# Threading the front of an mLSTM block with the tail of its S5 neighbour, with the convolution placed beside the projection and smaller score tiles

### What does this kernel compute?

```python
u_s, x_m, z_m, g_s, g_m = split(rmsnorm(h) @ w_in, [512, 1536, 2560, 3584])
# S5 branch
y = gelu(scan(u_s) @ c + d * u_s)
y = y * sigmoid(y @ w_glu + b_glu)
y_s = y @ w_ssm_out
# mLSTM branch
xc = silu(causal_conv4(x_m) + conv_b)
q, k, v = blockdiag(xc, wq), blockdiag(xc, wk), blockdiag(x_m, wv)   # 4x4 blocks
gates = concat(q, k, v) @ w_if + b_if       # 4 heads: log_i and log_f
# per head: D = exp(decay) where causal, s = (q k^T / 16) * D
h_m = (s @ v) / max(|sum s|, exp(-m))
h_m = sigmoid(z_m) * h_m
h_m = h_m * rsqrt(mean(h_m^2) + eps) * norm_g + skip * xc
y_m = h_m @ w_ml_out
h = h + (sigmoid(g_s) * y_s + sigmoid(g_m) * y_m) @ w_out
```

### What was edited?

The mLSTM front no longer follows the S5 tail but is mixed with it, and the barrier between the two is gone. The convolution is done during the projection: ScalarE makes the four scaled taps of a chunk and GpSimd adds them between the low parts of the packets; the block diagonals follow there on GpSimd, and the sigmoids are taken eight tiles at a time. k is copied out by VectorE, q by ScalarE. The key rows of the heads are cut as 128, 128 and 16 instead of 16, 128 and 128, which gives 256 + 144 + 16 = 416 columns in one PSUM bank, with two such banks. The order of the heads' steps changes on all three engines. Most `keep_warm` calls of the stage go, and the last goes from 40 to 12 matmuls. The core of the diff (deleted lines that the listing above shows are mostly left out):

```diff
+            c = n - CONV_AT
+            if 0 <= c < DC:
+                act.wait_ge(k.dve_emptied, tiles.base[0] + 4 + c + 1)
+                if c >= 4:
+                    act.wait_ge(k.ml_conv, c - 3)
+                act.activation(k.xc[:, c, :], k.xm[:, c, 0:TOK], ACT.Identity, bias=sm["conv_b"][:, c:c + 1],
+                               scale=cw[:, c, 0:1])
+                for j in range(1, 4):
+                    i = act.activation(k.taps[:, c % 4, j - 1, :], k.xm[:, c, j:j + TOK], ACT.Copy, scale=cw[:, c, j:j + 1])
+                i.then_inc(k.ml_tap, 1)
+            if n in SIGMOIDS_AT:
+                lo = SIGMOIDS_AT[n]
+                act.wait_ge(k.dve_emptied, tiles.base[0] + 12 + lo + DC)
+                s = k.sig[:, lo:lo + DC, :]
+                act.activation(s, s, ACT.Sigmoid).then_inc(k.sig_made, 1)
+            c = 2 * (n - SILU_AT)
+            if 0 <= c < DC:
+                for i in range(c, c + 2):
+                    act.wait_ge(k.ml_conv, i + 1)
+                    act.activation(k.xc[:, i, :], k.xc[:, i, :], ACT.Silu).then_inc(k.ml_xc, 1)
+        act.preload_act_table(ACT.Gelu_apprx_tanh)
...
-        keep_warm(k, pe, 28, 3)
         cu(S5_C - 1)
-        keep_warm(k, pe, 30, 3)
...
-        keep_warm(k, pe, 32)
...
-    all_end(k, block)
...
+        def tap(c, j):
+            return pool.tensor_tensor(k.xc[:, c, :], k.xc[:, c, :], k.taps[:, c % 4, j - 1, :], ALU.add)
+        def first_taps(c):
+            pool.wait_ge(k.ml_tap, c + 2)
+            k.pool(tap(c, 1))
+            k.pool(tap(c + 1, 1))
+            k.pool.settle(pool)
+            k.pool(tap(c, 2))
+        def last_taps(c):
+            k.pool(tap(c + 1, 2))
+            k.pool.settle(pool)
+            tap(c, 3).then_inc(k.ml_conv, 1)
+            tap(c + 1, 3).then_inc(k.ml_conv, 1)
...
+        steps = [lambda c=c, part=part: part(c) for c in range(0, DC, 2) for part in (first_taps, last_taps)]
+        for name, dst, free in (("wv", k.bd_v, 4), ("wq", k.bd_qk[:, 0], 8), ("wk", k.bd_qk[:, 1], 8)):
+            steps += [lambda a=(name, dst, lo, free): diagonals(*a) for lo in (0, 4)]
+        for n in range(first, last):
+            low(n)
+            for step in steps[n - first:n - first + 1]:
+                step()
...
+    spans = ((0, P), (P, P), (2 * P, TOK - 2 * P))
+    cols = ((0, SEQ), (SEQ, P + META), (SEQ + P + META, META))
+    asks = (META, P, 2 * P)
+    W = SEQ + P + 2 * META
...
+        for c in range(DC):
+            act.wait_ge(k.ml_qkv, 2 * c + 1)
+            act.activation(q_all[:, c, :], ps[:, (2 * c) % 3, 0:TOK], ACT.Copy).then_inc(k.act_emptied, 1)
+        act.preload_act_table(ACT.Sigmoid)
+        for j in range(4):
+            act.wait_ge(k.tile_done, pg + j // 2 + 1)
+            if j % 2 == 0:
+                refill(k, act, pg + j // 2)
+            act.activation(yg[:, j, :], ps[:, wide_bank[j], 0:SEQ], ACT.Sigmoid, bias=sm["b_glu"][:, j:j + 1]
+                           ).then_inc(k.s5_sig, 1)
...
             inverse(h)
             if h >= 1:
                 root(h - 1)
+            if h + 2 < ML_H:
+                decays(h + 2)
             act.wait_ge(k.ml_hz, h + 1)
             if h >= 2:
                 act.wait_ge(k.ml_ss, h - 1)
             act.activation(hsq[:, h % 2, :], hz[:, h % 2, :], ACT.Square).then_inc(k.ml_sq, 1)
-            if h + 2 < ML_H:
-                decays(h + 2)
         root(ML_H - 1)
...
+        for c in range(4):
+            k_copied(c)
+        dve.wait_ge(k.tile_done, AT["w_in"] + 36)
+        for j in range(4):
+            dve.wait_ge(k.s5_gelu, j + 1)
+            split(k, dve, j, y[:, j, :]).then_inc(k.s5_ys, 1)
+        for c in range(4, DC):
+            k_copied(c)
+        for c in range(4):
+            v_copied(c)
+        dve.wait_ge(k.tile_done, pg + 2)
+        for j in range(4):
+            gated(j)
+        for c in range(4, DC):
+            v_copied(c)
+        dve.wait_ge(k.sig_made, 2)
+        s5_out(0)
+        s5_out(1)
...
+        for n in range(2, 6):
+            s5_out(n)
+        for s in range(3):
+            vt_copied(s)
+        s5_out(6)
+        s5_out(7)
...
+            for i, (lo, n) in enumerate(spans):
+                first = asks[i] - lo
+                t = min(P, TOK - lo) - first
+                dd = part(d, i, n)[:, 0:t]
+                k.dve(dve.scalar_tensor_tensor(out=dd, in0=dd, scalar=1.0, in1=k.keep_ge[0:n, first:first + t],
+                                               op0=ALU.min, op1=ALU.mult))
...
+            two = cols[2][0]
+            dve.scalar_tensor_tensor(out=part(d, 2, META), in0=part(ps[:, 2 + b], 2, META), scalar=sc, in1=part(d, 2, META),
+                                     op0=ALU.mult, op1=ALU.mult)
+            dve.scalar_tensor_tensor(out=d[:, 0:two], in0=ps[:, 2 + b, 0:two], scalar=sc, in1=d[:, 0:two],
+                                     op0=ALU.mult, op1=ALU.mult).then_inc(k.ml_sT, 1)
...
         weighted(0)
         for h in range(ML_H):
+            denominator(h)
             if h + 1 < ML_H:
                 weighted(h + 1)
-            denominator(h)
+            divided(h)
             if h:
                 normed(h - 1)
-            divided(h)
         normed(ML_H - 1)
...
+        pe.wait_ge(k.ml_bd, 3)
+        for n in range(2 * DC):
+            m, c = n % 2, n // 2
+            if m == 0:
                 pe.wait_ge(k.ml_xc, c + 1)
...
+            if n < 3:
+                tiles.wait_emptied(pe, (34, 35, 33)[n])
+            elif n % 2:
+                pe.wait_ge(k.act_emptied, k.act_tiles + (n - 3) // 2 + 1)
+            else:
+                pe.wait_ge(k.ml_kc, (n - 3) // 2 + 1)
+            pe.matmul(ps[:, n % 3, 0:TOK], bd_qk[:, m, c, :], xc[:, c, :], start=True, stop=True).then_inc(k.ml_qkv, 1)
+        pe.wait_ge(k.s5_ys, 4)
+        for n in range(2):
+            wait_packet(k, pe, pg + n)
+            for i in range(2):
+                last = mm_packet(k, pe, pg + n, ps[:, wide_bank[2 * n + i], 0:SEQ], kc=4, col=P * i)
+            last.then_inc(k.tile_done, 1)
...
+            pe.matmul(ps[:, (2 * DC + c) % 3, 0:TOK], bd_v[:, c, :], k.xm[:, c, 3:3 + TOK], start=True, stop=True
+                      ).then_inc(k.ml_qkv, 1)
+            gate(0, c, q_all[:, c, :])
+            gate(1, c, k_all[:, c, :])
+            if c >= 2:
+                gate_v(c - 2)
...
+        s5_out(0)
         pe.wait_ge(k.ml_act, 1)
...
+        pe.matmul(ps[R, 0, 0:TOK], k.ident[0:2 * ML_H, ML_H:2 * ML_H], g8[0:2 * ML_H, :], start=True, stop=True
                   ).then_inc(k.ml_gf, 1)
+        s5_out(1)
+        s5_out(2)
...
+        s5_out(3)
...
+            if h >= 2:
+                pe.wait_ge(k.ml_sT, h - 1)
+            for i, (lo, n) in enumerate(spans):
+                for e in range(2):
+                    last = pe.matmul(part(ps[:, 2 + h % 2], i, n), kk(e, i), q(e, asks[i], TOK), start=(e == 0), stop=(e == 1),
+                                     skip_group_check=True)
             last.then_inc(k.ml_s, 1)
+        def weigh(o, lhs, b):
+            for i, (lo, n) in enumerate(spans):
+                last = pe.matmul(o[:, asks[i] - META:SEQ], lhs(i, n), part(sT[:, b], i, n), start=(i == 0), stop=(i == 2),
+                                 skip_group_check=True)
+            return last
         def outputs(h):
             b = h % 2
             pe.wait_ge(k.ml_sT, h + 1)
+            weigh(ps[:, b, 0:SEQ], lambda i, n: k.ones[0:n, :], b).then_inc(k.ml_num, 1)
             if h >= 2:
...
+                pe.wait_ge(k.ml_rms, h - 1)
             for e in range(2):
...
+                at = h * ML_D + e * P
+                last = weigh(ps[:, 4 + b, e * SEQ:(e + 1) * SEQ], lambda i, n: vt[0:n, i, at:at + P], b)
+            last.then_inc(k.ml_o, 1)
         def squares(h):
...
-            keep_warm(k, pe, 8, 7, SEQ)
             pe.wait_ge(k.ml_sq, h + 1)
             for e in range(2):
...
+                last = pe.matmul(ps[:, 4 + h % 2, 0:SEQ], k.ones, hsq[:, h % 2, e * SEQ:(e + 1) * SEQ],
+                                 start=(e == 0), stop=(e == 1))
             last.then_inc(k.ml_ss, 1)
         stab(0)
         stab(1)
         scores(0)
+        scores(1)
         for h in range(ML_H):
-            if h + 1 < ML_H:
-                scores(h + 1)
             outputs(h)
             if h >= 1:
                 squares(h - 1)
             if h + 2 < ML_H:
+                scores(h + 2)
                 stab(h + 2)
         squares(ML_H - 1)
...
-        keep_warm(k, pe, 40, 7)
...
+        keep_warm(k, pe, 12, 7)
```

More of the change, by code:

```diff
@@ L33 @@
 S5_SINES_AT = {1: 1, 3: 2, 5: 3}
+CONV_AT = 7
+SIGMOIDS_AT = {22: 0, 30: 8}
+SILU_AT = 31
+POOL_CONV_FROM = 12
 S5_TURN = 6.283185
@@ L1387, in _ @@
                                          in1=y_ps[j], op0=ALU.mult, op1=ALU.add).then_inc(k.s5_y, 1)
[L1389 to L1410, removed]
     @block.tensor
@@ L1469, in _ @@
[L1469 to L1476, removed]
-    all_end(k, block)
```

(169 more changed lines are left out.)

117 lines of the change are left out of this document (34 added, 83 removed).

### What did one profiled run look like?

One profiled execution on the slowest core, in us unless ns is written; L12 is line 12 of the kernel. 1 busy time (PEld: TensorE's weight loads), 2 busy tenths in 40 slices (PEclk: granted clock), 3 DMA queues, 4 the chain that ended last, 5 costly groups with the idle time before them and its releaser, 6 DMA issues.

```text
span 2151.0 us, 33304 instructions
## 1 busy us (share of the span) xinstructions
PE 1973.5 (92%) x11934; PEld 1519.8 (71%) x11950; DVE 1253.6 (58%) x2384; ACT 931.1 (43%) x1729; POOL 1259.1 (59%) x700
## 2 busy tenths in 40 slices
PE   8999999999999998999999988898998787777787
PEld 7999889999999996899988865488453232222222
DVE  4445364454544586454458783426866767766764
ACT  4444534444444446534463332225544444544443
POOL 7888647888688681488856660056754344343342
PEclk9999999999999999999999998899999999999999
DMA  7565434655456551366644420046999999999997
GB/s 234 185 185 178 133 111 147 185 183 183 145 184 185 156 178 57 95 185 183 184 128 135 128 88 11 1 143 224 397 420 420 421 421 421 420 422 421 421 421 300
DMA packets 98128, 486.16 MB, mean 226 GB/s; under 512 B 11872, under 2 KB 12896, under 8 KB 65008
## 3 DMA queue, kind: packets, MB, share of 16 engines
q1 hardware_dynamic: 60304, 213.30, 32.1%
q0 software_dynamic: 36864, 268.45, 30.1%
q10 hardware_dynamic: 864, 3.15, 0.4%
HBM read 483.81 MB, written 1.05 MB: 225 GB/s over the span
## 4 chain that ended last, share of the span: by engine, by line
PE 70%; DMA 13%; DVE 9%; ACT 4%; issue 2%; POOL 1%; DVEq 0%; ACTq 0%; POOLq 0%
PE ps L164 17%; PE ps L166 17%; PE ps L165 17%; DMA arena<-uv_tab,arena 13%; PE ps L2033 9%; PE ps L208 2%; DVE arena L2191 2%; ACT arena L1948 1%; PE ps L247 1%; DVE arena L1489 1%; PE ps L1437 1%; DVE h L621 1%; PE ps L1736 1%; PE ps L1426 0%; POOL arena L2083 0%
## 5 line engine op out<-in xcount | busy, mean ns | idle before, releaser
L434 POOL TENSOR_TENSOR split<-raw,split 128x1024 fp32r<-128x1024 f32 x392 | 946.4, 2416 | 506.9 <-ACT split L194 498.1
L194 ACT ACTIVATE split<-raw 128x1024 fp32r<-128x1024 f32 x398 | 421.3, 1059 | 689.0 <-PE ps L166 688.9
L164 PE MATMUL ps<-xs,split 128*128 128x256 f32 (+1 forms) x2384 | 681.0, 286 | 7.5 <-DVE xs L201 4.0
L165 PE MATMUL ps<-xs,split 128*128 128x256 f32 (+1 forms) x2384 | 671.7, 282 | 0.0
L166 PE MATMUL ps<-xs,split 128*128 128x256 f32 (+1 forms) x2384 | 671.6, 282 | 0.0
L2033 PE MATMUL ps<-arena 128*128 128x512 f32 x1024 | 503.2, 625 | 114.4 <-ACT arena L1948 114.4
L2033 PEld LDWEIGHTS ps<-arena 128*128 128x128 f32 x1024 | 182.7, 193 | 425.0 <-ACT arena L1948 270.3
L2083 POOL DMA_INDIRECT arena<-uv_tab,arena x256 | 272.7, 1065 | 351.1 <-PE ps L2033 326.7
L164 PEld LDWEIGHTS ps<-xs,split 128*128 128x128 f32 x2384 | 451.2, 189 | 27.6 <-issue 14.8
L166 PEld LDWEIGHTS ps<-xs,split 128*128 128x128 f32 x2384 | 451.9, 190 | 0.0
L165 PEld LDWEIGHTS ps<-xs,split 128*128 128x128 f32 x2384 | 449.3, 188 | 2.0 <-issue 1.7
(11 more groups left out here) (361 smaller groups left out, 1940.1 us busy)
## 6 DMA issues: line engine op xcount, KB each, us to landing
raw<-wstream SPq DMA_DIRECT2D x402, 512.0 KB, 3.5
arena<-uv_tab,arena POOLq DMA_INDIRECT x256, 15.2
arena<-small SPq DMA_DIRECT2D x1, 1291.0 KB
arena<-xT SPq DMA_DIRECT2D x1, 1024.0 KB, 5.6
arena<-keys ACTq DMA_DIRECT2D x1, 1024.0 KB, 7.5
arena<-rows ACTq DMA_DIRECT2D x1, 512.0 KB, 4.4
raw<-rows ACTq DMA_DIRECT2D x1, 512.0 KB, 7.9
out<-raw ACTq DMA_DIRECT2D x1, 512.0 KB, 8.3
```

What stands on the lines that cost most here:

```text
L164: pe.matmul(out, w_hi, x_hi, start=start, stop=False, **kw)
L165: pe.matmul(out, w_hi, x_lo, start=False, stop=False, **kw)
L194: act.activation(parts_of(k, m)[0], raw_slot(k, m), ACT.Copy).then_inc(k.hi_done, 1)
L434: pool.tensor_tensor(lo, raw_slot(k, n), hi.bitcast(F32), ALU.subtract).then_inc(k.lo_done, 1)
```

### How long did it take before?

| | before |
|---|---|
| median of 3 runs | 2153.93 us (2153.55 to 2155.64) |
| the profiled execution | 2152.78 us |
| its span | 2151.0 us |
| TensorE (PE) busy | 1973.5 us, 92% |
| VectorE (DVE) busy | 1253.6 us, 58% |
| ScalarE (ACT) busy | 931.1 us, 43% |
| GpSimd (POOL) busy | 1259.1 us, 59% |
| granted TensorE clock, mean | 0.983 |

### What was expected?

TensorE's own queue was taken to set the end, much of it filler or waiting. Gains of 27 us (front), 8 (heads) and about 7 (end filler), less 6 for the clock, net 36 us: 2118 us, range 2108 to 2130.

### What happened to the run time?

Run time went down by 2.4%.

The changed kernel takes 2102.62 us (median of 4 runs, 2101.85 to 2108.63) against 2154.78 us for the kernel before (4 runs): ratio 0.976, 95% interval 0.9737 to 0.9783. That is 52 us faster, outside the predicted range of 2108 to 2130.

A forecast was written before the change was run, and what follows sets the result against it.

The forecast's parts named there:

- the term for the heads: mLSTM heads: 8 us gained in all, from 224 fewer score columns and a new order that takes some waits off.
- The columns: Heads: 224 score columns fewer, five times per head, at 0.466/272 us per column, gain 1.9 us per head.
- The clock in the heads: 6 us set against the gain for a lower granted clock with less filler; 0.83 where TensorE idled nearly half a stretch.
- The front: Last S5 product to first head matmul: 52 us instead of 79.3 us, a gain of 27 us.
- The 8 us of waits: Front: waits that remain, for gelu, the y split between the k copies, and the end of the v copies.
- TensorE's work: Front: 44 us of useful work, from 48 matmuls, six GLU and output packets, and turning v.
- The q, k, v and gate matmuls: Front: 48 matmuls of the same size, 0.466 us each, cost 22.4 us.
- the turning of v: Front: adds about 5 us of TensorE work by column count.
- The filler at the end: Behind the heads: 28 filler matmuls fewer free about 7 us; the filler there ran 10.99 us.
- The way to a slower kernel: Projection: GpSimd's taps and diagonals delay packets, TensorE stalls, heads run at low clock; near 2165 us; chance of slower 0.03.

### Why was the prediction wrong?

The direction was right, the size was not: 36 us were forecast, 52 us came. Of the 50.9 us that the profiled span lost, the mLSTM heads gave 22.3 us, the front ahead of them 18.1, the filler behind them 8.3 and an earlier last S5 product 3.9; the rest of the kernel took 1.7 us more.

The step that failed is the term for the heads. The forecast gave them 8 us, of which 7.7 us were 224 fewer score columns, so the new order of their steps on the three engines was put at 0.3 us; and 6 us were taken off for a lower clock. The heads went from 57.1 to 34.9 us, and the main cause of the missing part is their order. With the old order put back and the 416 columns kept, they took 55.8 us without fillers and 52.1 us with the old fillers; with the old 640-column tiles in the new order they took 43.0 us. So the order, with the clock that came with it, is worth 17 to 21 us with the new tiles. With the old tiles it is worth 12.1 us (55.0 with all of the old heads behind the new front, 43.0 with only the tiles old), together with the old fillers and the second set of score banks, which differ between these two runs as well.

TensorE's queue shows what the 22.3 us are made of. Before, it waited 8.4 us in the heads and ran 32 fillers for 5.0 us, which stood in waits too: with all fillers of the heads deleted from the kernel before, it waited 12.5 us and the heads took 57.2 us. In the changed kernel it waits 3.5 us. That is about 10 us. About 7 us are the columns, and what is left, an estimated 5 us, is the granted clock, which the forecast had with the other sign.

What the old order cost stood in the trace of before, in the waits and not in the busy times. The square on ScalarE waited 15.3 us in four waits for the division on VectorE, which stood behind the normalisation of the head before; the decays of a later head stood behind that square. The wait was 15.3 us in all five kernels whose heads had the old order, with old or new tiles and with or without fillers, and 0.7 us in the three with the new one. I had added up TensorE's columns, as if its own work were all that the heads had to wait for; a loop through three engines held it up as well. The order was changed on all three engines at once, so no run tells which of the moves did most.

- **The columns (about right).** 1.9 us a head, 7.7 us in all, were forecast. At the full clock a head's scores took 2.6 us with the old tiles and 1.7 with the new, its sums and outputs 4.4 and 3.6: 1.7 us a head, about 7 us in all. In the new order the old tiles cost 8.1 us more, of which about 3 us were a lower granted clock at the start of that run, so about 5 us. In the old order the new tiles showed less: the heads went from 55.0 to 52.1 us with the fillers, and took 55.8 us without them, where a granted clock of 0.50 to 0.55 from 10 us on hid the columns.
- **The clock in the heads (wrong).** 6 us were set against the gain for fewer fillers, since the clock had been 0.83 where TensorE was idle for nearly half of a stretch. The new order feeds TensorE without a gap for 28 us, and the granted clock was 1.00 from 1309 to 1339 us with no filler at all; before, with 32 fillers, it was 0.66 in the first 10 us and 0.50 near the end. Gaps hurt: one added gap of 1.58 us in the new order cost the heads 3.2 us, twice its length. But not every fall has a gap right ahead of it: with the old tiles in the new order the granted clock was 0.66 in the first 10 us of the heads, with TensorE busy for 9.96 of them. Fillers mend gaps only in part: put back into the old order with the new tiles they raised the granted clock in the middle of the heads from 0.50 to between 0.84 and 0.97, yet the heads only went from 55.8 to 52.1 us, and taking the 32 fillers out of the kernel before left its heads at 57.2 us. The Trainium skill tells of such falls behind waits in another kernel, on the page "TensorE: Matmul & The Clock Gate", in the section "HAM oscillation — how this bites in real kernels": a loop that waits in each round starts each round throttled. The traces here agree in the fall, 3.18 us for 1.82 us of scores behind the gap.
- **The front (right way, 9 us too hopeful).** 52 us were forecast from the last S5 product to the first head matmul, 61.2 us measured, a gain of 18.1 instead of 27. The gain itself is waiting: from the end of the S5 product TensorE was idle for 14.3 us and ran fillers for 17.2 us before, and is idle for 7.7 us now, with no filler. The 8 us of waits were sized well: 5.6 us for the v copies, 1.8 us for the k copies behind the y split, 0.4 us at the end. TensorE's work was undersized: 52.2 us busy at a mean granted clock of 0.92, not 44. Before, the same work had already taken 46.9 us (64.1 busy, less the fillers) at 0.96. The q, k, v and gate matmuls took 26.0 us (9.1 for q and k, 16.9 for v and the gates) and not 22.4, the turning of v 7.5 us and not 5. No run parts what the moved convolution, the missing barrier and the threading each gave.
- **The filler at the end (right).** 7 us forecast, 8.3 us measured. With less filler and nothing else changed in the kernel before, the gap went from 11.9 to 5.8 us.
- **The filler ahead of the last S5 product (missed).** 28 matmuls, 5.99 us, stood in TensorE's queue ahead of a product whose input VectorE had finished at 1249.20 us, 3.4 us before it began. The product came 3.9 us earlier in the changed kernel, and 2.5 us earlier in the kernel before with the filler deleted. The rows of before (start us, us, engine, line, shapes):

```profile
1246.64 5.99 PE L208 MATMUL ps<-zero_bf 128*128 128x512 bf16 x27 [0.16 <-issue]
1252.56 1.05 PE L1437 MATMUL ps<-arena 128*32 128x256 f32 x4
...
1248.76 0.44 DVE L1373 SCALAR_TENSOR_TENSOR arena<-arena,ps 128x272 f32<-128x272 f32 x1
```

- **The way to a slower kernel (did not happen).** The taps on GpSimd did not hold up the projection: it ended no later than before, although GpSimd was busy 19.7 of 20 us in two stretches of it, and had been busy 12 of 20.

The wait of 5.6 us in the front has a cause that can be read, though it was not tested by a run. VectorE reaches the v copies only after the serial gate chain, and three steps of that chain, on 4 x 272 elements, took far longer than in the kernel before. VectorE's queue in the changed kernel (start us, us, engine, line, shapes, count):

```profile
1287.90 2.45 DVE L1658 SCALAR_TENSOR_TENSOR arena<-arena 4x272 f32<-4x272 f32 x1 [0.54 <-ACT arena L1560]
1291.40 0.43 DVE L1661 SCALAR_TENSOR_TENSOR arena<-arena 4x272 f32<-4x272 f32 x1 [1.05 <-ACT arena L1564]
1291.87 0.71 DVE L1664 TENSOR_TENSOR_SCAN arena<-arena 4x272 f32<-4x272 f32 x1
1292.61 2.44 DVE L1666 TENSOR_TENSOR arena<-arena 4x272 f32<-4x272 f32 x1
1295.09 2.75 DVE L1668 TENSOR_TENSOR_SCAN arena<-arena 4x272 f32<-4x272 f32 x1
```

and GpSimd's queue:

```profile
1287.67 2.39 POOL L438 TENSOR_TENSOR split<-raw,split 128x1024 fp32r<-128x1024 f32 x1 [17.46 <-ACT split L198]
1292.40 4.86 POOL L438 TENSOR_TENSOR split<-raw,split 128x1024 fp32r<-128x1024 f32 x2 [2.34 <-ACT split L198]
```

Each slow step began while GpSimd was subtracting, and ended 0.2 to 0.6 us behind the end of a subtraction (1290.35 and 1290.06; 1295.05, and 1294.83 as the middle of the pair; 1297.84 and 1297.26); the two steps between the subtractions took 0.43 and 0.71 us. In the kernel before the same three steps took 0.43, 0.43 and 0.71 us, so the overlap cost about 6 us. The Trainium skill states this rule on the page "SBUF — State Buffer", section "SBUF: two separate sides": a VectorE operation with two SBUF inputs and a GpSimd operation that reads SBUF share a port pair under an exclusive lock, and the later one waits. The trace agrees: the small steps took 2.44 to 2.75 us beside subtractions of about 2.4 us each.

### What carries over to other kernels?

Where several engines hand a head round a loop, list who waits for whom before adding up anyone's busy time: a step of the previous item placed ahead of a step that others wait for can cost its own length and its own wait, each round. First get the gaps out of TensorE's queue by ordering. Here that took about 10 us of waits and fillers out of the heads, the granted clock was 1.00 for 30 us, and the smaller tiles, which had shown 0 to 3 us in the old order, gave about 5 us. Filler matmuls belong where nothing behind them can start yet: here 28 of them stood ahead of a product that was ready, and 40 ran on after the next stage could have begun.

### What did the runs show that was not expected?

With the old order, the new tiles and no fillers, the granted clock fell to 0.50 behind a wait of 0.98 us and stayed there from about 1318 to 1357 us and longer, although TensorE was busy 9.71, 10.00 and 8.89 of 10 us; the doubled matmul times (6.57 us for 3.65) bear the record out. Behind a longer gap of 1.58 us in the new order the clock was back within 5 us. No run here tells why the one recovered and the other did not. With the old tiles in the new order the granted clock was 0.66 at the start of the heads, and 1.00 in the changed kernel, behind the same code; so a few us of the differences between the stretches are the clock of the one execution that was profiled.

Kernels with the same code up to there reached the last S5 product up to 4.7 us apart (1247.88 to 1252.62), and the product itself took 1.05 to 1.91 us behind a wait of about 2.8 us. The stretch behind the heads was 1.4 to 2.3 us longer in every kernel of this study than in the profile of the kernel before (750.0 us); this was not followed up.
